# Reordering work in the mixer phase of a two-layer hybrid encoder: a projection tile, the gate rows, a convolution, a head norm and a residual addition

**Trace summary.** One profiled execution on the slowest core, in us unless ns is written; L12 is line 12 of the kernel. 1 busy time (PEld: TensorE's weight loads), 2 busy tenths in 40 slices (PEclk: granted clock), 3 DMA queues, 4 the chain that ended last, 5 costly groups with the idle time before them and its releaser, 6 DMA issues.

```text
span 2511.8 us, 37876 instructions
## 1 busy us (share of the span) xinstructions
PE 2316.5 (92%) x13936; PEld 1999.9 (80%) x13937; DVE 1563.2 (62%) x1916; ACT 1147.1 (46%) x1495; POOL 248.7 (10%) x152
## 2 busy tenths in 40 slices
PE   7999989999998999988998997999898999989894
PEld 5777645888887777744898997999788998988893
DVE  3486564444442395564786664454787768888786
ACT  3422233122213432232675553434676557777774
POOL 2544100000002454200000000000000000000001
PEclk9999999999999999999999998999999999999997
DMA  5215593222203212003897784555797888989896
GB/s 179 87 42 207 175 321 141 98 86 85 100 17 101 87 57 84 35 1 116 304 352 262 268 278 161 190 199 206 266 355 281 284 292 306 354 309 351 315 350 229
DMA packets 89740, 497.75 MB, mean 198 GB/s; under 512 B 8960, under 2 KB 9104, under 8 KB 56752
## 3 DMA queue, kind: packets, MB, share of 16 engines
q1 hardware_dynamic: 85440, 481.47, 53.5%
q0 software_dynamic: 2304, 8.39, 0.9%
q10 hardware_dynamic: 1920, 6.82, 0.8%
HBM read 480.13 MB, written 51.45 MB: 212 GB/s over the span
## 4 chain that ended last, share of the span: by engine, by line
issue 53%; PE 36%; DVE 7%; DMA 2%; POOL 2%; ACT 1%; POOLq 0%; DVEq 0%; ACTq 0%
PE ps L691 7%; PE ps L692 7%; PE ps L693 7%; PE ps L1039 4%; PE ps L906 3%; PE ps L889 2%; DVE MIX L1818 1%; PE ps L997 1%; PE ps L677 1%; DMA X<-in_x 1%; POOL M L1734 1%; DVE M L2117 0%; POOL X L1738 0%; PE ps L742 0%; PE ps L986 0%
## 5 line engine op out<-in xcount | busy, mean ns | idle before, releaser
L2176 DVE TENSOR_TENSOR GUR<-REG,GUR 128x2048 fp32r<-128x2048 f32 x246 | 560.3, 2290 | 156.7 <-ACT GUR L1588 145.8
L1588 ACT ACTIVATE GUR<-REG 128x2048 fp32r<-128x2048 f32 x224 | 428.2, 1915 | 110.0 <-PE ps L1172 77.9
L1158 PE MATMUL ps<-M,REG 128*128 128x144 f32 (+2 forms) x2688 | 375.7, 303 | 29.3 <-issue 29.3
L1158 PEld LDWEIGHTS ps<-M,REG 128*128 128x128 f32 x2688 | 372.9, 193 | 30.1 <-issue 30.1
L1623 ACT ACTIVATE REG<-ps 128x208 f32<-128x208 f32 x224 | 77.1, 344 | 329.1 <-PE ps L1158 196.4
L1190 PE MATMUL ps<-GUR,HTL 128*128 128x256 f32 x1680 | 215.8, 289 | 10.9 <-DVE GUR L2176 10.9
L1190 PEld LDWEIGHTS ps<-GUR,HTL 128*128 128x128 f32 x1680 | 210.5, 196 | 11.7 <-issue 11.7
L1207 PE MATMUL ps<-GUR,HTL 128*128 128x512 f32 x840 | 206.0, 399 | 0.0
L2176 DVE TENSOR_TENSOR DR<-REG,DR 128x2048 fp32r<-128x2048 f32 x67 | 153.5, 2291 | 58.4 <-ACT DR L1588 58.4
L1172 PE MATMUL ps<-M,REG 128*128 128x144 f32 (+2 forms) x1344 | 186.0, 299 | 0.0
L1172 PEld LDWEIGHTS ps<-M,REG 128*128 128x128 f32 x1344 | 183.7, 190 | 0.0
(11 more groups left out here) (322 smaller groups left out, 3673.3 us busy)
## 6 DMA issues: line engine op xcount, KB each, us to landing
REG<-in_moe_gu SPq DMA_DIRECT2D x225, 1024.0 KB, 4.9
REG<-in_moe_d SPq DMA_DIRECT2D x112, 1024.0 KB, 7.3
REG<-in_w_in SPq DMA_DIRECT2D x50, 512.0 KB, 3.9
REG<-in_ffn_gu SPq DMA_DIRECT2D x22, 1024.0 KB, 5.1
moe_in<-in_zeros SPq DMA_DIRECT2D x25, 832.0 KB, 23.7
moe_out<-in_zeros SPq DMA_DIRECT2D x16, 832.0 KB, 55.6
REG<-in_ffn_d SPq DMA_DIRECT2D x11, 1024.0 KB, 4.9
REG<-in_w_out SPq DMA_DIRECT2D x4, 2048.0 KB, 10.3
```

The costliest lines, as they stand in the source:

```text
L1158: ins = mm(ps[j][:, 256 * s:256 * s + width], w[:, s, k, :], xet[:, k, 0:width], start=(k == 0), stop=(k == KD - 1))
L1588: fn(dst[:, 0, :], src, ACT.Copy).then_inc(sem("w_high"), 1)
L2176: return v.tensor_tensor(dst, src, high.bitcast(F32), ALU.subtract)
```

**Old kernel.**

| | us |
|---|---|
| median of three runs | 2513.61 |
| lowest and highest | 2506.79, 2516.38 |
| the profiled execution's own time | 2513.61 |
| its span in the trace | 2511.8 |
| PE busy in the span | 2316.5 (92%) |
| DVE busy | 1563.2 (62%) |
| ACT busy | 1147.1 (46%) |
| POOL busy | 248.7 (10%) |

**Computes.**

```python
for l in range(2):
    h = rmsnorm(x, norm_mix[l])
    proj = (h @ w_in[l]).astype(f32)
    (qa, ka, va, ga, ba, aa, qb, kb, vb, xc, gc, qd, kd, vd, rd, lrd) = jnp.split(proj, SPLIT_POINTS, axis=-1)
    o_a = gated_deltanet(qa, ka, va, ga, ba, aa, ...)   # conv + silu, then a triangular solve and a chunk scan
    o_b = diff_attention(qb, kb, vb, ...)
    o_c = rglru_block(xc, gc, ...)
    o_d = gla(qd, kd, vd, rd, lrd, ...)
    x = x + jnp.concatenate([o_a, o_b, o_c, o_d], axis=-1) @ w_out[l]
    h = rmsnorm(x, norm_ffn[l])
    x = x + (swiglu(h, ...) if l % 2 == 0 else moe_swiglu(h, ...))
return rmsnorm(x, norm_final)

def gated_deltanet(...):
    qkv = jax.nn.silu(causal_dwconv(jnp.concatenate([q, k, v], axis=-1), conv_w))
    ...
    a_kk = jnp.where(strict, jnp.einsum('bhnid,bhnjd->bhnij', kb, kc) * gamma, 0.0)
    sol = lax.linalg.triangular_solve(a_kk, rhs, left_side=True, lower=True, unit_diagonal=True)
    a_qk = jnp.einsum('bhnid,bhnjd->bhnij', qc, kc) * gamma
    ...

def gla(...):
    ...
    a_in = jnp.einsum('bhnid,bhnjd->bhnij', qc * jnp.exp(G - ref), kc * jnp.exp(ref - G))
    ...
    return rmsnorm(o, norm_g) * jax.nn.silu(r)
```

**Change tried.** Four pieces of work change their place, and no work is added or removed:

- The projection tile v1 is made after the scores of the gated linear attention, not before them, on PE and ACT, and takes its bank in that order.
- DVE does the gate rows right after the decays, ahead of the copies of the value tiles, and convolves v0 ahead of the update scan, not behind it.
- DVE does the head norm of mixer d between the two masked products `kk` and `qk`, not at level 1 of the solve.
- In the attention rounds DVE adds the part of the output projection at the end of a round, not at its start.

```diff
--- before.py
+++ after.py
@@ -372,9 +372,9 @@
         pj("gc0", "gc1", "sm", "qd", "kd", "rd0", "rd1", "k0", "k1", "q0")
         bk.take(*[("rg", l, p, w) for w in "ax" for p in range(2)])
         bk.take(("z", l), *[("vv", l, i) for i in range(NT)])
-        pj("q1", "v0", "v1")
+        pj("q1", "v0")
         bk.take(("dk", l), *[("da", l, h) for h in range(H)])
-        pj("ga0")
+        pj("v1", "ga0")
         bk.take(*[("du", l, c) for c in range(4)], ("gc", l), *[("gb", l, h) for h in range(H)])
         pj("ga1", "qb0")
         bk.take(*[("di", l, p) for p in range(2)], *[("dn", l, p) for p in range(2)])
@@ -828,9 +828,9 @@
             rglru(l)
             gla_decay(l)
             values(l)
-            tiles(l, "q1", "v0", "v1")
+            tiles(l, "q1", "v0")
             gla_scores(l)
-            tiles(l, "ga0")
+            tiles(l, "v1", "ga0")
             gla_updates(l)
             gdn_decay(l)
             tiles(l, "ga1", "qb0")
@@ -1457,10 +1457,10 @@
             tiles(l, "xc0", "xc1", "gc0", "gc1", "sm", "qd", "kd", "rd0", "rd1", "k0", "k1", "q0")
             rglru(l)
             gla_decay(l)
-            tiles(l, "q1", "v0", "v1")
+            tiles(l, "q1", "v0")
             u = use(("dk", l))
             free(fn(dkt, filled(act, u)[:], ACT.Copy), u)
-            tiles(l, "ga0", "ga1")
+            tiles(l, "v1", "ga0", "ga1")
             silus(l)
             for k in range(4):
                 act.wait_ge(sem("silu_a"), of_layer(l, "silu_a", k + 1))
@@ -1928,9 +1928,6 @@
             v.tensor_tensor(dqg, deG, qd, ALU.mult).then_inc(sem("d_prod"), 1)
             dve.wait_ge(sem("d_exp"), of_layer(l, "d_exp", 4))
             v.tensor_tensor(de3, de3, kd, ALU.mult).then_inc(sem("d_prod"), 1)
-
-        def gate_rows(l):
-            r = slice(32, 36)
             dve.wait_ge(sem("a_ln"), of_layer(l, "a_ln", 1))
 
             step(v.scalar_tensor_tensor(gt1[r, :], gt1[r, :], 0.0, gt2[r, :], ALU.max, ALU.add))
@@ -1998,12 +1995,11 @@
             rglru(l)
             gla_decay(l)
             values(l)
-            gate_rows(l)
             conv_a(l, "k0", "k1")
             gla_scores(l)
-            conv_a(l, "q0", "q1")
+            conv_a(l, "q0", "q1", "v0")
             gla_scan(l)
-            conv_a(l, "v0", "v1")
+            conv_a(l, "v1")
             gdn_decay(l)
             attention_tiles(l, "qb0")
             gla_out(l)
@@ -2031,6 +2027,8 @@
                 evacuated(dve, use(("bb", l, p)))
             attention_tiles(l, "kb1")
             for w, dst in (("kk", AT), ("qk", AQ)):
+                if w == "qk":
+                    head_norm(l, "d", 6, "d_g", srd)
                 for h in range(H):
                     dve.wait_ge(sem("gamma"), of_layer(l, "gamma", h + 1))
                     u = use((w, l, h))
@@ -2040,8 +2038,6 @@
             for h in range(H):
                 evacuated(dve, use(("qk", l, h)))
             for n in range(LEVELS):
-                if n == 1:
-                    head_norm(l, "d", 6, "d_g", srd)
                 for t in range(NT):
                     if n == 0:
                         u = use(("p", l, 0, t))
@@ -2104,8 +2100,6 @@
             filled(dve, use(("u", l, 1)))
             for n in range(H * NT):
                 h, i = n // NT, n % NT
-                if n and n % 2 == 0:
-                    add_part(l, "wc", (n - 1) // 4, (n - 1) // 2 % 2)
                 if n % 2 == 0:
                     scan_out(l, n // 2)
                 elif n // 2 < NC - 1:
@@ -2124,6 +2118,8 @@
                     combine(l, n - 1)
                 if h and i == 1:
                     gather(l, h - 1)
+                if n and n % 2 == 0:
+                    add_part(l, "wc", (n - 1) // 4, (n - 1) // 2 % 2)
             combine(l, H * NT - 1)
             add_part(l, "wc", NT - 1, 1)
             scan_end(l)
```

**Predicted.** PE was taken to bound the two layers' mixers, so only its waits, some 25 us per layer, counted. Projection +1, solve +1 and attention -4.5 gave -2.5 us per layer, -5 for both: 2513.61 - 5 = 2508.6 us, range 2499 to 2519.

**Effect.** New time over old: 1.0163, so slower.

| | before | after |
|---|---|---|
| median, us | 2510.65 | 2555.23 |
| lowest and highest | 2506.79, 2516.38 | 2544.89, 2558.64 |
| runs | 4 | 4 |
| the profiled execution's own time | 2513.61 | 2548.71 |
| its span | 2511.8 | 2546.9 |

The ratio after to before is 1.0163, 95% interval 1.0133 to 1.0194: the change makes the kernel slower by 1.6%, some 45 us. All 27 executions of the changed kernel on record lie between 2539.10 and 2560.64 us.

What follows compares the result with a forecast made beforehand.

Steps and rivals of the forecast that it cites:

- The attention rounds were to gain 4.5 us per layer: Attention: with the addition after the scan step, PE's 1.42 us wait and most of 0.76 behind it go; net -4.5 us.
- three later rounds at 0.8 us each: Attention: three later rounds, where copy and addition stood before the scan step, were to give about 0.8 us each.
- The solve was to lose 1 us per layer: Solve: the moved head norm delays the second product's banks by 3 to 6 us, first solve products wait; net +1 us.
- The projection was to lose 1 us per layer: Projection: new idle time around the scores, much of it replacing the last decay broadcast's wait; net +1 us per layer.
- 4.5 had been said: Projection: new PE idle time ahead of and among the scores, put at 4.5 us.
- the old wait of 3.76 us for the update scan: Projection: last decay broadcast's wait before the change; new idle time was to replace much of its 3.76 us.
- The other side: Slower case: projection idle time drops PE's clock, nothing absorbed, +5 us per layer, solve 2 us later; about 2522 us; slower 0.08.

**Why the prediction was wrong.**

The prediction was 2508.6 us, almost no change. Measured were 2555.23 us against 2510.65. The main cause is a PSUM bank, with PE's clock behind it. The moved addition frees the bank that the next round's transposes, or in some rounds its scores, have to claim, so that PE waited 11.4 us per layer for it where it had waited 9.9 us for the combination and the scan step; and PE then stood at half speed for 30.7 us instead of 13.7. Together that is 10.6 of the 22 us that each layer lost. With the addition as late as the change puts it, but a bank of its own for the output parts, that stretch took 96.7 us instead of 109.2; with the addition alone put back it took 96.7 in layer 0 and 98.5 in layer 1. The other 11.3 us were lost in the projection (7.4) and in the solve (3.9).

**The attention rounds were to gain 4.5 us per layer.** This is the step that failed, and it had the wrong sign. It looked only at what the addition does to DVE's queue. That part was right: the wait of 1.42 us for the scan step in the round of the X reload vanished. What it left out was the eight-bank rotation. After an output part come seven other takes (scan, two scores, transposes, update, two scores), and the eighth is the transposes of the next odd round; where a weighting product comes between, it is the second score. The addition used to stand before the combination that these transposes need as well, so the bank was long free when PE came. Behind the combination it became the last thing that PE waited for, 0.7 us later: 1.43 us instead of 0.76 in the first of these rounds. The gain was mis-sized too. It counted three later rounds at 0.8 us each, but the trace of the kernel before has only two later waits for the scan step, 0.79 and 0.63 us. With the bank out of the way the stretch was 1.9 and 2.2 us shorter than before, not 4.5, and 1.9 us of that appeared in layer 0 with the addition put back, too. Between these two kernels the stretch differs by nothing in layer 0 and by 2.1 us in layer 1, so a gain of the moved addition alone is not shown.

**The clock was left out of that step.** In this stretch PE's idle time rose by 1.9 us only, from 11.9 to 13.8, and its busy time by 8.8 us for the same 397 matmul records. Most of that is work at the lower of two levels: the output part behind a wait took 5.29 us at 1.2 GHz and 3.60 at 2.4. Five profiles hold the same attention code behind different projections and solves. In all their ten stretches (two layers each) PE is idle for 13.8 us, and their lengths line up with the time at half speed: 103.7 us with 17.1 at half speed, 105.6 with 20.5, 106.6 with 23.9, 109.2 with 30.7. That is 5.5 us for 13.6 us of half speed, or 0.4 for each. So of the 10.6 us in the profile after, 1.9 are idle time and about 7 (17.0 x 0.4) are the clock; the small rest is busy time that stays unexplained. The share of the clock is inferred from that line; no run here held the clock and let the waits vary. The Trainium skill, TensorE: Matmul & The Clock Gate, section "A second HAM failure mode: psum-queue depth-cycling", tells of a kernel that cycled through PSUM banks, where short pauses of PE between groups of matmuls came often enough to send the clock down and up again. The trace agrees: after the change no pause of PE in the stretch was longer than 2.5 us, and from the second output part on all seven have a half-speed stretch over them, where four had one before.

**The solve was to lose 1 us per layer.** The mechanism was right and the term too small, as it lost 3.9 and 4.0 us: the head norm, put between the two masked products, delays the banks that the transposes of v need. They waited 5.67 us; the waits of 5.4 us for GpSimd's masks shrank only to 3.6. With the norm back the solve returned from 106.9 to 102.9 us. Four norm operations took 5.6 us there, beside the masks of GpSimd. The prediction let them delay only the first products of the solve, and not the transposes that stand ahead of them in PE's queue.

**The projection was to lose 1 us per layer.** It lost 7.4 and 7.7. The waits came where they were forecast: 2.2 us for the product ahead of the scores and 3.5 us for the value copies, 5.7 together where 4.5 had been said. The step that failed was that they would replace the old wait of 3.76 us for the update scan. They replaced half of it (1.85 us stayed), because DVE reached the scan 7.7 us later, not 2.8. Of the 7.7 us, 0.7 are a later start of the layer and 2.8 the convolution. The other 4 or so come from DVE's operations that ran beside weight splits of GpSimd: a gate row took 2.72 us for 0.68 and the first steps of two convolutions 2.62 and 2.57 for 0.48, and the kernel before had less of this. Undone together the three moves give the 67.7 us of before again; the gate rows alone give 3.4 of it and the convolution alone 2.7. And the clock was not won back: half speed rose from 10.2 to 20.5 us between 62 and 200 us, and of the 7.4 us lost only about 3 are idle time of PE.

**The other side was priced at 2522 us.** It named the clock in the projection and a slower solve, which both came true and make 11 to 12 us per layer. It kept the gain of 4.5 us in the attention rounds, where 10.6 were lost. That is 15.1 us per layer, or 30 of the 33 us by which the measured time lay above it.

**What to carry to other kernels.**

When work that frees a buffer is moved, count the rotation on to the next claimer and ask what else that claimer waits for: here the addition was harmless for as long as it stood before the combination that the same transposes need. In a queue that is 88% busy in short bursts, a longer wait must be priced together with the matmuls behind it at half speed, since the profile shows that the clock cost more than the wait. A gap seen at one point of a fixed order (3.76 us for the scan) is no credit for new waits ahead of it, as what ends it may move too.

**What the runs showed of the hardware.**

DVE's operations between buffers in SBUF took much longer when GpSimd was splitting weights beside them. The first step of a convolution took 0.48 us alone and 2.62 us when it started at 154.56 us, in the changed kernel, with this GpSimd operation under way:

```profile
154.18 2.72 POOL L1716 TENSOR_TENSOR CHR<-REG,CHR 128x1024 fp32r<-128x1024 f32 x1
```

It ended at 157.18 us, 0.28 us behind GpSimd's. A gate row on four partitions took 2.72 us instead of 0.68 beside the split before that. In the kernel before, the splits fell on other operations: one that started at 139.84 us stretched the first step of the first convolution to 2.43 us. GpSimd waited for PE's tiles before its splits in both traces, so moving work on PE can move DVE's slow operations too. The Trainium skill, SBUF — State Buffer, section "SBUF: two separate sides", says that DVE and GpSimd share a port pair. Where DVE's operation works in a two-port mode or has two inputs in SBUF, the engine that starts first keeps the pair for its whole instruction and the other one blocks. The trace agrees: GpSimd's operation had started first, and the two ends lie 0.28 us apart. The gate row has two inputs in SBUF; whether the convolution's step worked in a two-port mode no trace shows.

The attention stretch of one and the same code took between 103.7 and 109.2 us, by how often the clock fell in it, while PE's idle time in it was 13.8 us each time. The length in a single profile is thus no measure of a wait of 1 or 2 us there; the idle time is the steadier one.
